# Batches of four expert rows from the first row on, in a fused two-block model kernel on Trainium2

## Chip, cores and metric

The kernel runs as one program on one core of one Trainium2 chip (trn2). The metric is the device time of one execution in microseconds. The kernel before takes 2825.83 us, the median of 3 runs (2824.25 to 2826.1).

## What is computed

The reference is two transformer blocks in float32 over 512 tokens of width 1,024. What bears on this case is the last layer of the second block, a mixture of single-row experts (`peer`). Each token has 8 heads; each head scores 2 x 128 keys, takes the 16 best of each half, the 16 best of their 256 sums, and so names 16 experts out of 16,384. Cut to that:

```python
q = (hn @ w_q).reshape(B, T, PEER_HEADS, 2, PEER_HALF)
s = jnp.einsum('bthpd,hpkd->bthpk', q, sub_keys)
s_top, i_top = lax.top_k(s, PEER_TOPK)
cand = s_top[..., 0, :, None] + s_top[..., 1, None, :]
best, pos = lax.top_k(cand.reshape(B, T, PEER_HEADS, n_cand), PEER_TOPK)
gates = jax.nn.softmax(best, axis=-1)
...
u = u_emb[ec]
a = jax.nn.gelu(jnp.einsum('nd,nkd->nk', xc, u))
return jnp.einsum('nk,nkd->nd', gc * a, v_emb[ec])
```

So each token needs 128 rows of `u_emb` and the same 128 rows of `v_emb`, each of 1,024 floats.

## The kernel before, in words

The program writes one stream of instructions for each engine by hand, with semaphores between them. The first 1,490 us are the other layers; the last 1,330 us are the expert layer, and the change lies wholly in it.

The 512 tokens are four tiles of 128. A tile and a head make an *item* (`ITEMS` = 32), and its 16 chosen experts per token make 16 *rows* (`N_ROWS` = 512). A row is one gather: for each of 128 tokens, on its own partition, 2,048 floats, u and v of its expert side by side (`in_peer_uv`). Rows go through a ring of buffers. `row_place` gives row i its buffer: eight places for rows below 104, ten for rows 104 to 183, fourteen afterwards, since further places are free only when weights and keys are no longer needed. `ROW_BEFORE` is the row that had the place last.

Each engine has its part in a row:

- **GpSimd** (L2113) issues the gather, as soon as the item's indices are there (`idx_ready`) and the row before in that place has been read (`row_used`). It goes through the rows in order.
- **VectorE** (`dots`, L1977) waits for the row and forms its dot product with the token, into one column of `DOTS`.
- **ScalarE** (`activate`, L1432) applies the Gelu to the columns of a whole batch, when the last dot of the batch is done.
- **VectorE** (`weigh`, L1986) multiplies them by the gates of the batch.
- **ScalarE** (`diagonals`, L1441) makes of each column a diagonal 128 x 128 matrix, in four buffers.
- **TensorE** (`weighted_rows`, L1112) multiplies diagonal and v, in two halves of 512 columns (four MATMUL instructions for a row in the trace), adds them up in PSUM, and signals `row_used` for the row.

`BATCHES` sets how many rows share one Gelu, one `weigh` and one turn of the loops: two for rows 0 to 159 (items 0 to 9, eight batches each), four for the others (four batches each). `ITEM_BATCHES[n]` lists the batches of item n.

The rest of the work stands in the order written out in the loops over items and batches:

- On VectorE, between `dots(b)` and `weigh(b)`, a quarter of the selection for the item after next: `best_keys` for either half of the keys, `best_pairs`, `experts` (L1917 to L1962). `steps_at` says behind which batches: 1, 3, 5 and 7 of an item's eight, or 0 to 3 of its four.
- On TensorE, during the items 0 to 9 (`QUERY_ITEMS`), the query projections of heads 3 to 7: sixteen steps for a head, one behind each batch (`query_steps`, L1078), and `key_scores` (L1094) behind batch 3 of each second item.
- On ScalarE the copies of their results out of PSUM (`query_out`, `scores_out`, both at L1147) and the exponentials of the softmax (`topk_exp`, L1425) behind fixed batches.

SyncE loads the weights of the projections as their slots in a ring of three come free, the last blocks during the items 0 to 9.

Of the kernel before, what the change touches and what calls it, by code (L numbers as in the profile page):

```python
# [30 lines left out]
ITEMS = 32  # L31
N_ROWS = 16 * ITEMS
QUERY_ITEMS = 10
BATCHES = [range(i, i + 2) for i in range(0, 16 * QUERY_ITEMS, 2)] + [range(i, i + 4) for i in range(16 * QUERY_ITEMS, N_ROWS, 4)]
ITEM_BATCHES = [[b for b, rows_ in enumerate(BATCHES) if rows_[0] // 16 == n] for n in range(ITEMS)]

ITEM_TILE = [n % 2 if n < 16 else n // 8 for n in range(ITEMS)]
# [65 lines left out]
def build(nc, a, out):  # L103
# [8 lines left out]
    with ctx:  # L112
# [210 lines left out]
        def bank(j, n=512, lo=0, p0=0, p1=P):  # L323
            return psum[p0:p1, j[0] * 512 + lo:j[0] * 512 + lo + n]

        def claim(pe, j):

            if j[1] > 1:
                pe.wait_ge(bank_free[j[0]], j[1] - 1)

        def done(ins, j):
            ins.then_inc(bank_full[j[0]], 1)

        def full(eng, j):

            eng.wait_ge(bank_full[j[0]], j[1])
# [174 lines left out]
        def _(pe):  # L511
            mm = nc.tensor.matmul

            def weights(name, i):

                b = first_block[name] + i
                slot = BLOCK_SLOT[b]
                pe.wait_ge(w_full[slot], 16 * BLOCK_SLOT[:b + 1].count(slot))
                return wring[:, slot, :, :, :]
# [32 lines left out]
            def release_block(job):  # L552

                pe.wait_ge(bank_full[job[0]], job[1])
                pe.sem_inc(S["w_used"], 1)
# [512 lines left out]
            def query_steps(h, first, last):  # L1068

                w = weights("peer_q", h // 2)  # L1070
                for n in range(first, last):
                    p, k = divmod(n, KC)
                    j = j_pq[h][p]
                    if k == 0:
                        claim(pe, j)
                    if (h, p) == (0, 0):
                        pe.wait_ge(S["h_ready"], 32 + k + 1)
                    ins = mm(bank(j), w[:, 2 * (h % 2) + p, k, :], H[:, k, 0:L], start=(k == 0), stop=(k == KC - 1))  # L1078
                    if k == KC - 1:
                        done(ins, j)  # L1080
                if last == 2 * KC and h % 2 == 1:
                    release_block(j_pq[h][1])
# [4 lines left out]
            def key_scores(h):  # L1087
                read_out(pe, j_pq[h])
                for q in range(2):
                    j = j_sc[h][q]  # L1090
                    claim(pe, j)
                    for m in range(4):
                        t, p = 2 * q + m // 2, m % 2
                        ins = mm(bank(j, P, m * P), PQ[:, 2 * (h % 2) + p, t * P:(t + 1) * P], SUBK[:, 2 * h + p, :],  # L1094
                                 start=True, stop=True)
                    done(ins, j)


            def weighted_rows(b):

                for i in BATCHES[b]:
                    n, e = divmod(i, 16)
                    t = ITEM_TILE[n]
                    first = n == TILE_FIRST[t] and e == 0
                    last = n == TILE_LAST[t] and e == 15
                    if first:
                        for q in range(2):
                            claim(pe, j_y[t][q])
                    pe.wait_ge(row_full[ROW_PLACE[i]], 16 * ROW_USE[i])
                    pe.wait_ge(S["diag_ready"], i + 1)  # L1110
                    for q in range(2):
                        ins = mm(bank(j_y[t][q]), DIAG[i % 4], ROW[ROW_PLACE[i]][:, D + 512 * q:D + 512 * q + 512],  # L1112
                                 start=first, stop=last)
                        if last:
                            done(ins, j_y[t][q])
                    if last:
                        pe.wait_ge(bank_full[j_y[t][1][0]], j_y[t][1][1])
                        pe.sem_inc(S["row_used"], 1)
                    else:
                        ins.then_inc(S["row_used"], 1)  # L1120
# [10 lines left out]
            for n in range(ITEMS):  # L1131
                for q, b in enumerate(ITEM_BATCHES[n]):
                    weighted_rows(b)
                    if n <= QUERY_ITEMS and n % 2 == 0 and q == 3:
                        key_scores(n // 2 + 2)
                    if n < QUERY_ITEMS:
                        k = 8 * (n % 2) + q
                        query_steps(3 + n // 2, k, k + 1)


        @block.scalar
        def _(act):
# [270 lines left out]
            def query_out(h, p):  # L1413
                copy_out(j_pq[h][p], PQ[:, 2 * (h % 2) + p, :])
# [8 lines left out]
            def topk_exp(n):  # L1423
                act.wait_ge(S["topk_max"], n + 1)
                fn(gexp[:, :], best[:, :], ACT.Exp, bias=nbest[:, :], accum_out=gsum[:, :]).then_inc(S["topk_exp"], 1)  # L1425

            def activate(b):

                rows_ = BATCHES[b]
                act.wait_ge(S["u_dotted"], rows_[-1] + 1)  # L1430
                x = DOTS[:, rows_[0]:rows_[-1] + 1]
                fn(x, x, ACT.Gelu_apprx_tanh).then_inc(S["gelu_done"], 1)  # L1432

            def diagonals(b):

                act.wait_ge(S["wgt_ready"], b + 1)
                for i in BATCHES[b]:
                    if i >= 4:
# [4 lines left out]
            def square(t):  # L1443

                act.wait_ge(S["y_free"], t + 1)
                fn(JUNK[:, :], HTT[:, t, :], ACT.Square, accum_out=fsq[:, t:t + 1]).then_inc(S["fin_sq"], 1)
                act.wait_ge(S["fin_sq"], t + 1)

            def roots(first, last):
                fn(frt[:, first:last], fsq[:, first:last], ACT.Sqrt, bias=eps_col[:, :], scale=1.0 / D)\  # L1450
                    .then_inc(S["fin_sqrt"], 1)
# [11 lines left out]
            for n in range(ITEMS):  # L1463
                for q, b in enumerate(ITEM_BATCHES[n]):
                    if (n, q) == (28, 0):
                        for t in range(3):
                            square(t)
                        roots(0, 3)
                    if (n, q) == (0, 0):
                        query_out(2, 1)  # L1470
                    activate(b)
                    if n + 2 < ITEMS and q == (5 if n < QUERY_ITEMS else 2):
                        topk_exp(n + 2)
                    diagonals(b)
                    if n < QUERY_ITEMS and n % 2 == 1 and q == 1:
                        h = 3 + n // 2
                        full(act, j_sc[h - 2][1])
                        query_out(h, 0)
                    if 2 <= n <= QUERY_ITEMS and n % 2 == 0 and q == 1:
                        query_out(2 + n // 2, 1)  # L1480
                    if n < QUERY_ITEMS and n % 2 == 0 and q == 5:
                        scores_out(n // 2 + 2)
                    if n == QUERY_ITEMS + 1 and q == 0:
                        scores_out(7)
# [5 lines left out]
        def _(dve):  # L1490
# [48 lines left out]
            for t in range(6):  # L1539
                for h in range(4):  # L1540
                    i = 4 * t + h
# [8 lines left out]
            for i in range(8):  # L1550
                g, s = divmod(i, 2)
                lo, n = SEGS[s]
# [4 lines left out]
            for i in range(8):  # L1557
                g, s = divmod(i, 2)
                lo, n = SEGS[s]
# [13 lines left out]
            for i in range(8):  # L1573
                h, s = divmod(i, 2)
                lo, n = SEGS[s]
# [271 lines left out]
            for i in range(64):  # L1847
# [16 lines left out]
                if 6 <= i < 6 + KC:  # L1864
                    k = i - 6
# [106 lines left out]
            def dots(b):  # L1972

                for i in BATCHES[b]:
                    dve.wait_ge(row_full[ROW_PLACE[i]], 16 * ROW_USE[i])
# [4 lines left out]
            def weigh(b):  # L1980

                i, k = BATCHES[b][0], len(BATCHES[b])
                n, e = divmod(i, 16)
# [25 lines left out]
            select(1)  # L2009
            read_out(dve, j_th + j_tx)  # L2010
            for n in range(ITEMS):
                steps_at = (1, 3, 5, 7) if n < QUERY_ITEMS else (0, 1, 2, 3)
                for q, b in enumerate(ITEM_BATCHES[n]):
                    dots(b)
                    if n + 2 < ITEMS and q in steps_at:
                        step = steps_at.index(q)
                        if step < 2:
                            best_keys(n + 2, step)
                        elif step == 2:
                            best_pairs(n + 2)  # L2020
                        else:
                            experts(n + 2)
                    weigh(b)
                    if q == 1 and n - 1 in TILE_LAST:
                        add_y(ITEM_TILE[n - 1])
                    if n == 28 and q == 3:
                        dve.wait_ge(S["fin_loaded"], 16)
                        finish(0, 0, 3)
# [226 lines left out]
```

## Time and profile before

| what | value |
|---|---|
| median of 3 runs | 2825.83 us |
| the profiled execution, its time | 2824.21 us |
| the profiled execution, its span from first to last instruction | 2822.4 us |
| TensorE's mean granted clock, as a share of full speed | 0.957 |
| busy: TensorE matmuls, VectorE, ScalarE, GpSimd | 2475.7, 1411.2, 647.6, 622.6 us |
| moved by DMA | 648.73 MB, of it 552.21 MB in the queue of the gathers |

Times in the profile are microseconds from the start of the span. PE is TensorE, DVE VectorE, ACT ScalarE, POOL GpSimd, SP SyncE; L1112 is line 1112 of the kernel. In a line of the timeline the columns are start, duration, engine, line and operation, output and input, count, and in brackets how long the engine had been idle before and what ended that. A piece of the chain that ended last is start, duration and what; one named "DMA arena<-in_peer_uv" runs from the start of a gather on GpSimd to its landing. A window's columns are named with its group; the granted clock is 1.00 at 2.4 GHz and 0.50 at 1.2 GHz, and a value between is a mean over the window. A busy TensorE is not TensorE at its peak, since the ends of matmuls are modelled.

### The profile page before, as it was taken

What the parts mean: (1) busy time and instruction counts of PE and PEld (TensorE: products, weight loads), DVE (VectorE), ACT (ScalarE), POOL (GpSimd) and SP (SyncE); (2) the same over time, 40 slices, a digit from 0 to 9 for tenths busy, and PEclk for the clock granted to TensorE, in tenths of its full rate; (3) what the DMA queues carried; (4) which work ended last, traced back from release to release, by engine and by line L of the source; (5) the groups of instructions that cost most, each with busy time, mean ns of one, the idle gap of its engine ahead of it and who ended that gap; (6) DMA issues with size and microseconds to landing.
All of it is one profiled execution on the core that took longest, in us unless ns stands there. A gap on an engine that the chain in (4) does not pass through costs nothing.

```text
span 2822.4 us, 22388 instructions
## 1 busy us (share of the span) xinstructions
PE 2475.7 (88%) x7438; PEld 1193.7 (42%) x7438; DVE 1411.2 (50%) x3662; ACT 647.6 (23%) x1528; POOL 622.6 (22%) x559
## 2 busy tenths in 40 slices
PE   6999999999999999999999898987777777777776
PEld 2456554436544555544644333433333333333332
DVE  0010221136332755411217677777777777777774
ACT  2000012116211133411322222222222222122311
POOL 0002000010000000000003454444444444444442
PEclk8999999999989979999999999999999999999999
DMA  7103241100101200012108999999999999999995
GB/s 314 60 30 113 110 174 57 67 0 1 67 30 63 105 1 30 30 60 90 45 30 337 421 408 421 421 421 410 422 421 421 421 422 421 422 421 421 419 418 246
DMA packets 83233, 648.73 MB, mean 230 GB/s; under 512 B 9346, under 2 KB 9634, under 8 KB 11058
## 3 DMA queue, kind: packets, MB, share of 16 engines
q0 software_dynamic: 75776, 552.21, 47.3%
q1 hardware_dynamic: 7346, 95.11, 8.9%
q8 instruction: 61, 1.00, 0.2%
q14 instruction: 50, 0.41, 0.0%
HBM read 645.19 MB, written 2.10 MB: 229 GB/s over the span
## 4 chain that ended last, share of the span: by engine, by line
PE 59%; DMA 29%; DVE 8%; issue 2%; ACT 2%; POOL 1%; SPq 0%; ACTq 0%; DVEq 0%; POOLq 0%; PEldq 0%
DMA arena<-in_peer_uv,newton 27%; PE psum L528 23%; PE psum L1112 10%; PE psum L604 3%; PE psum L1078 2%; DVE arena L1977 2%; PE psum L897 2%; PE psum L914 2%; PE psum L584 1%; PE psum L931 1%; PE psum L561 1%; PE psum L701 1%; PE psum L751 1%; PE psum L944 1%; PE psum L539 1%
## 5 line engine op out<-in xcount | busy, mean ns | idle before, releaser
L1112 PE MATMUL psum<-arena 128*128 128x512 f32 x2048 | 976.3, 630 | 255.8 <-ACT arena L1441 254.8
L1977 DVE CUSTOM_DVE_ANT_0 arena<-arena 128x1024 f32<-128x1024 f32 x512 | 621.5, 1224 | 311.7 <-DMA arena<-in_peer_uv,newton 307.7
L2113 POOL DMA_INDIRECT arena<-in_peer_uv,newton x512 | 584.1, 1141 | 805.4 <-PE psum L1112 666.3
L1112 PEld LDWEIGHTS psum<-arena 128*128 128x128 f32 x2048 | 403.2, 202 | 819.9 <-issue 819.6
L528 PE MATMUL psum<-arena 128*128 128x512 f32 (+3 forms) x1696 | 663.9, 551 | 16.4 <-DVE arena L1630 4.6
L528 PEld LDWEIGHTS psum<-arena 128*128 128x128 f32 (+1 forms) x1696 | 319.2, 189 | 355.8 <-issue 343.2
L1147 ACT ACTIVATE arena<-psum 128x512 f32<-128x512 f32 (+9 forms) x335 | 176.4, 541 | 807.3 <-PE psum L528 363.7
L1441 ACT ACTIVATE arena<-ident,newton 128x128 f32<-128x128 f32 x512 | 168.5, 392 | 246.6 <-DVE newton L1986 242.4
L1432 ACT ACTIVATE arena<-arena 128x4 f32<-128x4 f32 (+1 forms) x168 | 34.4, 205 | 710.1 <-DVE arena L1977 710.1
L1078 PE MATMUL psum<-arena 128*128 128x512 f32 x256 | 123.7, 593 | 1.4 <-DVE arena L1630 1.1
L604 PE MATMUL psum<-arena 128*128 128x512 f32 x192 | 85.6, 608 | 12.8 <-DVE arena L1525 12.5
L1694 DVE TENSOR_REDUCE small<-psum 128x1 f32<-128x768 f32 (+1 forms) x48 | 37.5, 780 | 112.1 <-PE psum L1011 73.7
L2038 POOL DMA_DIRECT2D arena<-in_sub_keys x1 | 0.5, 530 | 412.2 <-PE psum L1031 412.2
L1780 DVE SCALAR_TENSOR_TENSOR arena<-arena,vec 128x512 f32<-128x512 f32 x120 | 82.2, 742 | 0.0
L1835 DVE CUSTOM_DVE_ANT_0 arena<-psum,arena 128x128 f32<-128x128 f32 (+3 forms) x64 | 31.4, 491 | 99.2 <-PE psum L897 99.1
L1607 DVE TENSOR_SCALAR newton<-psum 128x512 f32<-128x512 f32 (+1 forms) x11 | 6.8, 617 | 135.1 <-PE psum L681 108.4
L1078 PEld LDWEIGHTS psum<-arena 128*128 128x128 f32 x256 | 47.9, 190 | 59.3 <-issue 58.3
L604 PEld LDWEIGHTS psum<-arena 128*128 128x128 f32 x192 | 37.4, 196 | 60.2 <-issue 59.2
L897 PE MATMUL psum<-arena 64*128 64x128 f32 (+3 forms) x128 | 57.9, 540 | 2.4 <-DVE small L1835 2.1
L539 PE MATMUL psum<-arena,small 128*2 128x256 f32 x384 | 45.5, 391 | 15.1 <-DMA arena<-in_weights 13.7
L914 PE MATMUL psum<-arena 128*64 128x128 f32 x320 | 53.7, 305 | 0.0
L2076 POOL COPY arena<-arena 32x768 f32<-32x768 f32 x8 | 7.1, 935 | 210.3 <-DVE arena L1680 210.3
(266 smaller groups left out, 1992.3 us busy)
## 6 DMA issues: line engine op xcount, KB each, us to landing
arena<-in_weights SPq DMA_DIRECT2D x44, 2048.0 KB, 8.7
arena<-in_peer_uv,newton POOLq DMA_INDIRECT x512, 20.7
arena<-in_xin POOLq DMA_DIRECT2D x1, 3072.0 KB, 17.1
arena<-in_dft_l POOLq DMA_DIRECT2D x1, 2048.0 KB, 15.1
arena<-in_cmp_w POOLq DMA_DIRECT2D x1, 2048.0 KB, 7.6
out<-arena SPq DMA_DIRECT2D x4, 512.0 KB, 9.1
arena<-in_pool_band POOLq DMA_DIRECT2D x1, 1280.0 KB, 6.0
arena<-in_fnet_w POOLq DMA_DIRECT2D x1, 1024.0 KB, 21.9
```

The source lines that it names most:

```text
L528: ins = mm(bank(j, n, p1=m), w[:, k, 0:m], src[:, k, lo:lo + n], start=(k == 0), stop=(k == kc - 1))
L539: ins = mm(bank(jobs[b], 256, 256 * half, 64 * half, 64 * half + 2), cond[:, k, :], w[:, 2 * half:2 * half + 2, k, :], start=(k == 0), sto ...
L604: ins = mm(bank(j), H[:, k, t * P:(t + 1) * P], w[:, :, k, :], start=(k == 0), stop=(k == KC - 1))
L897: done(mm(bank(j, n), q, src[r:r + 64, 0:n], start=True, stop=True), j)
L914: ins = mm(bank(jo, P, qt * P, p0=64 * g, p1=64 * g + 64), VSW[:, kt, P * br + 64 * g:P * br + 64 * g + 64], PT2[:, i % 4, kt * P:(kt + 1) ...
L1078: ins = mm(bank(j), w[:, 2 * (h % 2) + p, k, :], H[:, k, 0:L], start=(k == 0), stop=(k == KC - 1))
L1112: ins = mm(bank(j_y[t][q]), DIAG[i % 4], ROW[ROW_PLACE[i]][:, D + 512 * q:D + 512 * q + 512], start=first, stop=last)
L1147: ins = fn(dst, bank(j, n, lo, p0, p1), func)
L1441: fn(DIAG[i % 4], ident[:, :], ACT.Copy, scale=GATES[:, n, e:e + 1]).then_inc(S["diag_ready"], 1)
L1780: ins = v.scalar_tensor_tensor(out=CACC[:, c, :], in0=src, scalar=w, in1=CACC[:, c, :], op0=ALU.mult, op1=ALU.add)
L1977: v.tensor_tensor_reduce(out=u, in0=u, in1=HNT[:, ITEM_TILE[i // 16], :], scale=1.0, scalar=0.0, op0=ALU.mult, op1=ALU.add, accum_out=DOTS ...
L2113: g.indirect_dma_start(out=ROW[ROW_PLACE[i]][:, :], out_offset=None, in_=a["peer_uv"], in_offset=bass.IndirectOffsetOnAxis(ap=IDX[:, n, e: ...
```

## The change

All 512 rows go in batches of four. The places in the order that were counted in batches of two are counted anew: `steps_at` is (0, 1, 2, 3) for all items, so that in items 0 to 9 a selection step stands behind each batch of four; `key_scores` stands behind batch 1 in place of 3; two projection steps stand behind each batch in place of one; `topk_exp` and `scores_out` stand behind batch 2 in place of 5, `query_out` behind batch 0 in place of 1. The buffers, `row_place`, the gathers and the rows' order stay as they are.

```diff
--- before.py
+++ after.py
@@ -31,7 +31,7 @@
 ITEMS = 32
 N_ROWS = 16 * ITEMS
 QUERY_ITEMS = 10
-BATCHES = [range(i, i + 2) for i in range(0, 16 * QUERY_ITEMS, 2)] + [range(i, i + 4) for i in range(16 * QUERY_ITEMS, N_ROWS, 4)]
+BATCHES = [range(i, i + 4) for i in range(0, N_ROWS, 4)]
 ITEM_BATCHES = [[b for b, rows_ in enumerate(BATCHES) if rows_[0] // 16 == n] for n in range(ITEMS)]
 
 ITEM_TILE = [n % 2 if n < 16 else n // 8 for n in range(ITEMS)]
@@ -1131,11 +1131,11 @@
             for n in range(ITEMS):
                 for q, b in enumerate(ITEM_BATCHES[n]):
                     weighted_rows(b)
-                    if n <= QUERY_ITEMS and n % 2 == 0 and q == 3:
+                    if n <= QUERY_ITEMS and n % 2 == 0 and q == 1:
                         key_scores(n // 2 + 2)
                     if n < QUERY_ITEMS:
-                        k = 8 * (n % 2) + q
-                        query_steps(3 + n // 2, k, k + 1)
+                        k = 8 * (n % 2) + 2 * q
+                        query_steps(3 + n // 2, k, k + 2)
 
 
         @block.scalar
@@ -1469,16 +1469,16 @@
                     if (n, q) == (0, 0):
                         query_out(2, 1)
                     activate(b)
-                    if n + 2 < ITEMS and q == (5 if n < QUERY_ITEMS else 2):
+                    if n + 2 < ITEMS and q == 2:
                         topk_exp(n + 2)
                     diagonals(b)
-                    if n < QUERY_ITEMS and n % 2 == 1 and q == 1:
+                    if n < QUERY_ITEMS and n % 2 == 1 and q == 0:
                         h = 3 + n // 2
                         full(act, j_sc[h - 2][1])
                         query_out(h, 0)
-                    if 2 <= n <= QUERY_ITEMS and n % 2 == 0 and q == 1:
+                    if 2 <= n <= QUERY_ITEMS and n % 2 == 0 and q == 0:
                         query_out(2 + n // 2, 1)
-                    if n < QUERY_ITEMS and n % 2 == 0 and q == 5:
+                    if n < QUERY_ITEMS and n % 2 == 0 and q == 2:
                         scores_out(n // 2 + 2)
                     if n == QUERY_ITEMS + 1 and q == 0:
                         scores_out(7)
@@ -2009,7 +2009,7 @@
             select(1)
             read_out(dve, j_th + j_tx)
             for n in range(ITEMS):
-                steps_at = (1, 3, 5, 7) if n < QUERY_ITEMS else (0, 1, 2, 3)
+                steps_at = (0, 1, 2, 3)
                 for q, b in enumerate(ITEM_BATCHES[n]):
                     dots(b)
                     if n + 2 < ITEMS and q in steps_at:
```

## Rows read from the trace of the kernel before

**Rows 1.** The page's head and slices of the span: DMA share in tenths, GB/s
```profile
span 2822.4 us, 22388 instructions
...
DMA  7103241100101200012108999999999999999995
...
GB/s 314 60 30 113 110 174 57 67 0 1 67 30 63 105 1 30 30 60 90 45 30 337 421 408 421 421 421 410 422 421 421 421 422 421 422 421 421 419 418 246
```

**Rows 2.** Windows: us, busy by engine, granted clock, DMA share, GB/s
```profile
1640.00:1860.00 220.00, 197.40 (x481) 86.78 (x480) 163.89 (x449) 59.16 (x162) 102.19 (x90) 0.99 1.01 421
...
2020.00:2800.00 780.00, 594.33 (x1230) 246.22 (x1229) 562.39 (x1444) 174.34 (x466) 342.27 (x301) 0.93 1.00 416
```

**Rows 3.** GpSimd's waits over the span: total us, times, longest
```profile
POOL arena L2113 <- PE psum L1112: 666.3, 418, 15.2
```

**Rows 4.** Chain that ended last, batches of two: start us, us, what
```profile
1698.05 11.62 DMA arena<-in_peer_uv,newton
...
1719.50 10.07 DMA arena<-in_peer_uv,newton
```

**Rows 5.** The same chain, batches of four, 2,196 to 2,312 us
```profile
2196.25 18.67 DMA arena<-in_peer_uv,newton
...
2219.22 5.37 PE psum L1112 x8
...
2224.85 20.87 DMA arena<-in_peer_uv,newton
...
2249.66 3.69 PE psum L1112 x8
...
2253.61 21.92 DMA arena<-in_peer_uv,newton
...
2280.95 5.22 PE psum L1112 x8
...
2286.43 19.87 DMA arena<-in_peer_uv,newton
...
2311.46 3.69 PE psum L1112 x8
```

**Rows 6.** Timeline, batches of four: gather, matmuls, gather
```profile
2223.13 0.95 POOL L2113 DMA_INDIRECT arena<-in_peer_uv,newton  x1 [4.88 <-PE psum L1112]
...
2230.75 7.10 PE L1112 MATMUL psum<-arena 128*128 128x512 f32 x16 [2.75 <-ACT arena L1441]
...
2232.98 0.95 POOL L2113 DMA_INDIRECT arena<-in_peer_uv,newton  x1 [3.75 <-PE psum L1112]
```

**Rows 7.** Timeline: the first gather; windows: the 5 us behind its start
```profile
1491.27 1.02 POOL L2113 DMA_INDIRECT arena<-in_peer_uv,newton  x1 [97.44 <-DVE newton L1959]
...
1491.00:1496.00 5.00, 4.70 (x12) 1.96 (x11) 4.59 (x22) 0.60 (x1) 3.82 (x4) 1.00 0.59 205
```

**Rows 8.** Windows and timeline around 1,625 us; landings of the gathers from 1,624 to 1,633
```profile
1620.00:1640.00 20.00, 20.00 (x56) 9.48 (x55) 15.63 (x42) 7.40 (x18) 11.45 (x9) 1.00 0.94 371
...
1625.00:1626.00 1.00, 1.00 (x4) 0.41 (x3) 0.21 (x2) 0.99 (x2) 1.00 (x1) 1.00 0.32 131
...
1628.59 1.96 POOL L2113 DMA_INDIRECT arena<-in_peer_uv,newton  x1 [0.30 <-issue]
...
DMA to landing us min/median/max: 7.7/7.9/8.0
```

**Rows 9.** Timeline of the first batch
```profile
1505.11 1.23 DVE L1977 CUSTOM_DVE_ANT_0 arena<-arena 128x1024 f32<-128x1024 f32 x1 [1.82 <-DMA arena<-in_peer_uv,newton]
...
1512.74 5.31 PE L1112 MATMUL psum<-arena 128*128 128x512 f32 x8 [2.92 <-ACT arena L1441]
...
1516.61 1.91 POOL L2113 DMA_INDIRECT arena<-in_peer_uv,newton  x1 [15.22 <-PE psum L1112]
```

**Rows 10.** Lines, 1,640 to 1,860 us: count, busy us, mean ns, idle before
```profile
L1078 PE MATMUL psum<-arena 128*128 128x512 f32 x86 | 43.9, 592 | 0.0
...
L1432 ACT ACTIVATE arena<-arena 128x2 f32<-128x2 f32 x44 | 9.0, 204 | 108.8 <-DVE arena L1977 108.8
```

## The prediction

> **What bounds the kernel now.** I read the slices of the span first [rows 1]. From slice 22 on, about 1,490 us, the share of the 16 DMA engines is 9 to the end at some 420 GB/s: this is the stage of the 512 expert rows, and it is bound by their transfers. A gather brings 128 x 2,048 floats, 1.05 MB; at the 421 GB/s of the stretch 1,640 to 1,860 us [rows 2] that is 2.49 us for each row, so four rows take 9.96 us, eight 19.9, an item of sixteen 39.8. Whatever lets these engines idle is lost for good, since nothing later is faster. Whatever doesn't, costs nothing.
>
> What starts a gather is seen in GpSimd's waits [rows 3]: 666 us, 418 times, for TensorE's matmul at L1112, the last reader of a buffer. The first 104 rows share eight buffers, rows 104 to 183 ten, the later ones fourteen (`row_place`). So there is a loop: row lands, dot product, softmax step, weights, diagonal, matmul, release, next gather, transfer. The question of this case is whether the loop closes before the DMA engines run out of queued rows.
>
> The chain that ended last shows the slack of the pairs [rows 4]: gather to landing takes 11.62 us in one turn and 10.07 in another. That is queueing as well as transfer; a gather issued later would land at the same time, down to the time that it needs by itself.
>
> **The change, part by part.**
>
> *The loop with four.* The kernel before already runs batches of four from row 160 on, so its parts are in the trace. In `dots`, step, `weigh` on VectorE one selection step stands between the last row's dot and the weights of the whole batch. From the landing of the fourth row to the first matmul [rows 5]: 2249.66 - (2224.85 + 20.87) = 3.94 us with the first step (`best_keys` 0), 4.30 with the second, 5.16 with `best_pairs`, 5.42 with `experts`. From there to the gather that reuses the first row's buffer: 2232.98 - 2230.75 = 2.23 us [rows 6]. Landing to reissue is thus 6.17, 6.53, 7.39 and 7.65 us.
>
> With eight places and batches of four, the first row of a batch is replaced by the first row of the batch after next, which is due five rows after the fourth one landed, at 5 x 2.49 = 12.45 us. What is left for the gather itself is 12.45 less the above: 6.28, 5.92, 5.06 and 4.80 us. The pairs had 10 to 11.6: the first row of a four now waits for two more rows to land, and the rows that in a pair had no step ahead of their weights now have one.
>
> *What a gather needs when nothing is queued.* The trace has no clean row for it, so I bound it. From below: the very first gather starts at 1491.27, and in 1,491 to 1,496 us 205 GB/s x 5 us = 1.03 MB have moved [rows 7]; the row can't land before some 4.8 us. From above: around 1,625 us the DMA share falls to 0.32, so the queue was nearly empty, and the gathers issued there take 7.7 to 8.0 us [rows 8]; one of them spent 1.96 us on GpSimd where 0.95 is usual [rows 6, 8], so a usual one would take about 6.7. I take 6.5, nearer to the second row since it is a landing and the first only bytes moved. (The Trainium skill, page DMA: Bandwidth & Descriptors, section Anatomy of one DMA — SWDGE (gpsimd) path, gives such a transfer about 2.0 us plus its bytes at 436 GB/s; an estimate from it for 1.05 MB is 4.4 us, by which every gather would still be in time and the sum would hold only the first batch's delay. The 7.7 us does not agree, though it counts from the gather's start.)
>
> *The sum.* At 6.5 us the four steps are late by 0.22, 0.58, 1.44 and 1.70 us. Alternate batches use alternate halves of the eight places, so there are two loops: batches 0 and 2 of an item (0.22 + 1.44 = 1.66 us) and batches 1 and 3 (0.58 + 1.70 = 2.28). Rows land in one order, so the slower loop sets both: 2.3 us per item. The places released by rows 0 to 95 are refilled under this rule, six items; I count 5.5, as the first cycle starts from eight queued rows: 5.5 x 2.28 = 12.5 us. At 4.8 us it is 0; at 7.7 it is 5.5 x (1.78 + 2.90) = 25.7.
>
> *The first batch.* Before, the matmuls of rows 0 and 1 start at 1512.74 and row 8 is gathered at 1516.61; row 1's dot starts at 1505.11, as the row lands [rows 9]. Row 3 lands two rows later, at about 1,510.1, and with the first step's 3.94 us the matmuls start at 1,514.0, or 1.3 us later. That is the upper end; the lower is 0, since rows 0 to 7 are still landing then. I take 1.
>
> *From row 104 on.* Ten places give 2 x 2.49 = 4.98 us more: 9.8 us even behind `experts`. That covers 7.7; cost nothing, gain nothing. With that cover gone it would be the same 2 us per item for 3.5 items.
>
> *TensorE.* Two projection steps behind each four are as many as one behind each pair. Per batch: 7.10 us for four rows [rows 6] and two steps of 43.9 / 86 x 2 = 1.02 each [rows 10], 9.1 us, beneath 9.96. `key_scores` (16 short matmuls, once in two items) falls behind the second batch, whose successor starts late anyway behind `best_pairs`, so I cost it at nothing; with that pause gone it would delay one release in two items. But TensorE now waits once per four rows instead of often and briefly. Its clock matters: in 1,640 to 1,860 us it was granted 0.99, in 2,020 to 2,800, with batches of four and no projections, 0.93 [rows 2], that is, it falls there from 2.4 to 1.2 GHz now and then. Such a fall at a batch's start costs 3.91 - 2.23 = 1.68 us in the loop (2223.13 less the start at 2219.22) [rows 5, 6]. TensorE's share would be (4 x 9.1 + 1) / 42.1 = 0.89, by 0.90 (197.4 of 220) in the pair stretch and 0.76 in the later one [rows 2]; the first is nearer, so I take one or two falls, 2.5 us, with 0 and 19 (one at each of 11 batches) as ends.
>
> *Spared and moved work.* 40 Gelus of 0.20 us on ScalarE [rows 10] and 40 multiplies of the weights on VectorE go: 8 and 7 us of engines that wait for landings; nothing. `query_out`, `scores_out`, `topk_exp` and the steps of VectorE keep their rows or move by two, and each is needed at the earliest an item later or at the same place in the order. GpSimd's and SyncE's instructions are the same; only their releases come later. The last weight block is loaded after the same rows.
>
> Together 12.5 + 1 + 2.5 = 16 us, on 2824.21 of the profiled execution: 2840.2. The median shown is 1.6 above it, so 2842.
>
> **The rivals.**
>
> *The gathers keep up (not slower).* If an unqueued gather needs at most some 5 us, all four steps close in time and only the first batch's 1 us is left: 2827. For it: the 4.8 us at which the first row's bytes had moved, and gaps of one loop can hide in the other. Against it: the 7.7 us. It decides at a gather time of 4.8 to 5.3. The page's rule above is this rival. Chance 0.20.
>
> *The clock falls with every batch.* The longer pause behind each four lets TensorE's clock fall at the start of nearly every batch of the governing loop: 11 x 1.68 = 18.5 us more in place of 2.5, 2858. For it: 0.93 in the later stage. Against it: the 0.89 share. (The Trainium skill, page TensorE: Matmul & The Clock Gate, section Part 1, calls the throttled state the default, which activity releases; the two stretches agree, 0.99 at the busier and 0.93 at the less busy.) Chance 0.18.
>
> *A gain.* The pairs themselves let the DMA engines idle around 1,625 us: 371 GB/s in place of 421 over 20 us are 2.4 us [rows 2, 8]. If fours avoided that and as much again elsewhere, 2821, not yet over 0.2%. Chance 0.02 that more than that is found.
>
> **How the numbers follow.** The main case, loss in the eight-place loop with a 6.5 us gather, has 0.60 and gives 2842; its own range is 2832 to 2852. 0.2% is 5.65 us, about what a measurement of this kernel can tell from no change: 2820 to 2831.5 counts as same. The range reaches down to the case that keeps up, 2827, and up to 2862 (25.7 for the slow gather, 1.3, and some falls of the clock). Faster 0.02, same 0.20, slower 0.78.
>
> **What would show it.** In the changed profile: between some 1,525 and 1,780 us a DMA share that dips once per batch and some 405 GB/s instead of 421; gathers there with 6 to 8 us to landing instead of 10 to 12; the chain alternating gather, landing, step, diagonal, matmul with the four steps' times above; from row 104 on 421 GB/s again; TensorE's granted clock near 0.97. I am wrong if the DMA share stays at 1 in that stretch (the gather needs less than I took), if the clock's falls carry most of the loss, or if the dips go on after row 104.

## The result, and the profile after

The changed kernel takes 2855.04 us (median of 4 runs, 2848.37 to 2861.55) where the kernel before takes 2825.04: 30 us more, a ratio of 1.0107 with a 95% interval of 1.0083 to 1.0132. The profiled execution took 2855.9 us, with a span of 2854.1.

Single runs of one kernel lie up to 13 us apart (2814 to 2827 us in a set of 17 of the kernel before). In the profiles, part of such a difference lies ahead of the first gather, which starts at 1,483 to 1,485 us in three of them and at 1,490 to 1,494 in the others. The profiles are therefore also compared by the time from the first gather to the end of the span: 2822.4 - 1491.3 = 1331.1 us before, 2854.1 - 1492.6 = 1361.5 after. The loss is in that part whole: 30.4 us. This is one execution of each kernel.

The slices of the changed kernel's span, which answer to [rows 1], with the granted clock in tenths on top:

```profile
PEclk8999999999989988999999999999999899999998
DMA  7103231100102200012119999999999999999995
GB/s 310 59 30 122 114 163 59 59 0 1 66 30 92 74 1 30 30 62 86 55 40 369 378 365 363 417 421 419 422 421 421 421 421 421 421 421 421 420 418 245
```

Slices 22 to 25 (counted from one), from about 1,500 to 1,780 us, move 363 to 378 GB/s; those behind them, but for the last, move 417 to 422. The windows of the same kernel say it more sharply (they answer to [rows 2]: us, busy by engine, granted clock, DMA share, GB/s):

```profile
1540.00:1780.00 240.00, 201.13 (x444) 87.25 (x445) 154.00 (x399) 52.37 (x136) 87.19 (x82) 0.92 0.92 365
1820.00:1900.00 80.00, 72.06 (x177) 31.68 (x176) 59.19 (x157) 19.92 (x53) 36.61 (x33) 1.00 1.01 421
2050.00:2800.00 750.00, 573.09 (x1185) 236.70 (x1184) 547.16 (x1415) 169.87 (x451) 343.03 (x296) 0.93 1.01 421
```

The kernel before, in nearly the same stretch:

```profile
1540.00:1760.00 220.00, 194.34 (x462) 84.70 (x462) 161.81 (x436) 59.52 (x160) 98.06 (x86) 0.98 1.01 417
```

In 1,540 to 1,780 the DMA engines move 365 GB/s, where before they moved 417, so (1 - 365/417) x 240 = 30 us are lost there. Idle engines alone would make (1 - 0.92/1.01) x 240 = 21 us of it; the rest is that they also move less while they are busy. Behind the stretch, with ten places and still with batches of four and projections, the share is 1.01 at once. Row 103, the last with eight places, lands 32 us later than before, counted from the first gather, and the end comes 30.4 later: nothing more is lost, and some 2 us are given back.

The chain that ended last, in the changed kernel from 1,632 to 1,774 us (start us, us, what; [rows 4] before):

```profile
1632.59 9.50 DMA arena<-in_peer_uv,newton
1642.11 1.23 DVE arena L1977 x2
1647.51 8.65 PE psum L1112 x16
1656.41 9.33 DMA arena<-in_peer_uv,newton
1665.77 1.23 DVE arena L1977 x2
1670.04 8.82 PE psum L1112 x16
1679.12 9.34 DMA arena<-in_peer_uv,newton
...
1693.87 8.82 PE psum L1112 x16
1702.95 9.35 DMA arena<-in_peer_uv,newton
...
1716.60 9.92 PE psum L1112 x16
...
1737.16 10.39 DMA arena<-in_peer_uv,newton
...
1751.50 7.12 PE psum L1112 x16
...
1758.88 9.49 DMA arena<-in_peer_uv,newton
...
1773.29 5.38 PE psum L1112 x8
```

Here the loop stands written out. It goes through the fourth row of a batch: gathered at 1632.59, landed 9.50 us later, matmuls at 1647.51 (5.42 us after the landing, `experts`), all 16 of them, and at 1656.41 the gather that takes its place. One turn is 1656.41 - 1632.59 = 23.8 us for eight rows, which the DMA engines could move in 19.9. From landing to matmul the turns read 5.42, 4.30 (1670.04 - 1665.74), 5.41, 4.30: batches 3 and 1 of an item in alternation, the loop that the prediction named as the slower one. Near the end the chain changes to the other one, with 3.95 and 4.92 us. The x16 that take 8.65 to 9.92 us, where 7.12 is the time at full clock, are those behind a fall of TensorE's clock.

How the rows of one batch come back, in the changed kernel's timeline:

```profile
1590.37 0.94 POOL L2113 DMA_INDIRECT arena<-in_peer_uv,newton  x1 [9.53 <-PE psum L1112]
...
1591.62 1.60 POOL L2113 DMA_INDIRECT arena<-in_peer_uv,newton  x1 [0.30 <-PE psum L1112]
1593.53 0.94 POOL L2113 DMA_INDIRECT arena<-in_peer_uv,newton  x1 [0.30 <-issue]
...
1596.08 1.22 DVE L1977 CUSTOM_DVE_ANT_0 arena<-arena 128x1024 f32<-128x1024 f32 x1
...
1599.38 1.23 DVE L1977 CUSTOM_DVE_ANT_0 arena<-arena 128x1024 f32<-128x1024 f32 x1 [2.08 <-DMA arena<-in_peer_uv,newton]
...
1601.81 1.23 DVE L1977 CUSTOM_DVE_ANT_0 arena<-arena 128x1024 f32<-128x1024 f32 x1 [1.20 <-DMA arena<-in_peer_uv,newton]
```

The three gathers are those of the first three rows of a batch, and the three dots are theirs. The first dot did not wait for its row: the row gathered at 1590.37 was there by 1596.08, within 5.7 us. The second waited for the row gathered at 1591.62, the third for that gathered at 1593.53: 7.76 and 8.28 us from gather to dot, with one and two other gathers under way at their issue. The prediction had reckoned with 6.5 for the first row, and had not asked what the others need.

### The profile page after: what moved, and what is told of

Its sections match the earlier page's. It is cut to its first block, busy times and chain, and to the rows that moved or that the text cites. A ratio compares the mean times of both kernels' runs of the same rounds, so it can differ in the third digit from the quotient of the medians.

```text
span 2854.1 us, 22269 instructions
## 1 busy us (share of the span) xinstructions
PE 2491.3 (87%) x7438; PEld 1198.3 (42%) x7438; DVE 1407.7 (49%) x3622; ACT 635.2 (22%) x1488; POOL 617.9 (22%) x559
## 4 chain that ended last, share of the span: by engine, by line
PE 55%; DMA 31%; DVE 9%; issue 2%; ACT 2%; POOL 1%; SPq 0%; ACTq 0%; DVEq 0%; POOLq 0%; PEldq 0%
DMA arena<-in_peer_uv,newton 29%; PE psum L528 23%; PE psum L1112 9%; PE psum L604 3%; DVE arena L1977 2%; PE psum L897 2%; PE psum L914 2%; DMA arena<-in_weights 1%; PE psum L584 1%; PE psum L931 1%; POOL arena L2113 1%; PE psum L751 1%; PE psum L944 1%; PE psum L701 1%; PE psum L561 1%
## 5 line engine op out<-in xcount | busy, mean ns | idle before, releaser
L1432 ACT ACTIVATE arena<-arena 128x4 f32<-128x4 f32 x128 | 26.3, 205 | 757.8 <-DVE arena L1977 757.8
```

## The experiments

Each ratio stands against the runs of the kernel before beside it on the same chip; the last column is the time from the first gather to the end in the one profiled execution.

| kernel | median us (before beside it) | ratio, 95% interval | first gather to end |
|---|---|---|---|
| before | | | 1331.1 |
| changed | 2855.04 (2825.04) | 1.0107, 1.0083 to 1.0132 | 1361.5 |
| pairs to row 111 | 2823.18 (2824.45) | 1.0003, 0.9988 to 1.0018 | 1330.2 |
| fours to row 111 | 2854.74 (2824.45) | 1.0126, 1.0100 to 1.0151 | 1360.7 |
| fours, weights first | 2827.96 (2824.45) | 1.0033, 1.0017 to 1.0048 | 1334.7 |
| fours, clock held up | 2853.40 (2824.45) | 1.0127, 1.0109 to 1.0145 | 1358.6 |
| fours, long steps moved | 2839.73 (2824.84) | 1.0052, 1.0035 to 1.0069 | 1346.1 |
| fours, short steps moved | 2839.13 (2824.84) | 1.0052, 1.0032 to 1.0072 | 1350.2 |
| pairs, six places | 2872.69 (2824.84) | 1.0160, 1.0141 to 1.0178 | 1380.7 |
| pairs, projections bunched | 2817.04 (2824.84) | 0.9985, 0.9966 to 1.0005 | 1328.9 |
| fours, weights first, clock held up | 2842.07 (2823.20) | 1.0070, 1.0047 to 1.0092 | 1350.3 |
| pairs, weights first | 2822.72 (2823.20) | 1.0002, 0.9991 to 1.0014 | 1330.0 |

**Where in the rows.** Two kernels split the change at row 112, the first multiple of an item behind the eight-place rows. Here the one with pairs ahead; the other has `PAIR_ITEMS = (7, 8, 9)`. The counts of `steps_at`, `query_steps` and the copies follow `PAIR_ITEMS` in both.

```diff
-BATCHES = [range(i, i + 4) for i in range(0, N_ROWS, 4)]
+PAIR_ITEMS = (0, 1, 2, 3, 4, 5, 6)
+BATCHES = [range(i, i + k) for n in range(ITEMS) for k in ((2 if n in PAIR_ITEMS else 4),) for i in range(16 * n, 16 * n + 16, k)]
```

> Batches of two for items 0 to 6 (rows 0 to 111), of four from item 7 on. Theory S (short loop): the loss arises where four rows share eight places, rows 0 to 103, so this kernel is back at the kernel before, ratio 0.999 to 1.001, with 420 GB/s between 1,640 and 1,780 us. Rival O (the order of the moved steps, or the batches in rows 112 to 159, cost something by themselves): about a third of the 30 us stays, some 2835 us.

> The reverse: batches of four for items 0 to 6, of two for items 7 to 9. Theory S: all of the loss is there, 2848 to 2861 us as in the changed kernel, and the DMA share is 1 from row 104 on. Rival O: some 2845, ten less than the changed kernel.

Pairs there: nothing is lost. Fours there and pairs behind: all is lost. So the loss needs fours among the rows with eight places, and rows 112 to 159 cost nothing either way. The window of the second kernel, beside the 417 before, shows the DMA engines short of work just as in the changed one:

```profile
1540.00:1760.00 220.00, 183.70 (x415) 79.31 (x414) 141.07 (x369) 47.09 (x125) 85.97 (x76) 0.93 0.94 367
```

**The step out of the loop.** In items 0 to 9 the weights are formed ahead of the selection step, and the softmax exponential stands behind the diagonals (the second edit, on ScalarE, is not printed).

```diff
                     dots(b)
+                    if n < QUERY_ITEMS:
+                        weigh(b)
                     if n + 2 < ITEMS and q in steps_at:
...
-                    weigh(b)
+                    if n >= QUERY_ITEMS:
+                        weigh(b)
```

> The changed kernel with the weights of a batch formed ahead of the selection step in items 0 to 9 (and the softmax exponential behind the diagonals), so the step is out of the loop: landing of the fourth row to reissue falls from 6.2 to 7.7 us to about 4.6, which leaves 7.8 us for a gather. Theory S: even with a fall of TensorE's clock (1.7 us) a gather of 6 us is in time, the DMA share is 1, and the time is 2823 to 2829 us. Rival C (the loss is made by the falls of the clock behind each pause, not by the length of the loop): the pauses stay, twelve or so falls stay in rows 0 to 103, and half or more of the loss stays, 2840 or more.

Of 30.4 us 3.6 are left. In the chain of this kernel (the gather's piece, then the batch's matmuls) a landing at 1631.98 + 11.67 = 1643.65 is followed by matmuls at 1645.92, 2.27 us in place of 3.9 to 5.4; with the 2.23 of [rows 6] the reissue comes 4.5 us after the landing. The gathers on this chain take 10 to 12 us again, which means that they queue. No run separates the two edits.

```profile
1631.98 11.67 DMA arena<-in_peer_uv,newton
1645.92 5.40 PE psum L1112 x12
1653.48 10.04 DMA arena<-in_peer_uv,newton
```

**The clock.** Two matmuls by a matrix of zeros add nothing to the sums, but halve TensorE's pause in items 0 to 6 (the matrix and its filling are not printed):

```diff
                         query_steps(3 + n // 2, k, k + 2)
+                        if n < 7:
+                            pe.wait_ge(S["u_dotted"], BATCHES[b + 1][-1] + 1)
+                            for _ in range(2):
+                                mm(bank(j_y[ITEM_TILE[n]][0]), zeros[:, :], H[:, 0, 0:L], start=False, stop=False)
```

> The changed kernel with two extra matmuls by a matrix of zeros behind the projection steps of items 0 to 6, held until the next batch's last dot is done, so that TensorE's pause is cut in two and its clock stays up (the sums don't change). Rival C: with the granted clock at 0.98 or more between 1,540 and 1,780 us the loss is gone but for 4 us, 2825 to 2830. Theory S: the steps best_pairs and experts still reissue too late for a gather of 5.5 to 6 us, so 10 to 18 us stay, 2836 to 2844, and the DMA share still dips about twice per item.

Both were wrong. The clock was held, as this kernel's window shows, and the loss stayed:

```profile
1540.00:1760.00 220.00, 206.40 (x494) 90.40 (x493) 142.00 (x369) 47.70 (x127) 88.00 (x76) 0.98 0.97 374
```

0.98 in place of 0.92, and 1358.6 in place of 1361.5 us: the falls are worth some 3 us of 30 by the profiles, and nothing by the ratios (1.0127, where the changed kernel has 1.0107 and fours to row 111 have 1.0126). And theory S, with a gather of 5.5 to 6 us, had allowed only 10 to 18. Its chain shows what was wrong with it:

```profile
1649.17 7.12 PE psum L1113 x16
1656.54 9.74 DMA arena<-in_peer_uv,newton
1670.58 7.12 PE psum L1113 x16
1677.96 10.23 DMA arena<-in_peer_uv,newton
...
1722.03 10.60 DMA arena<-in_peer_uv,newton
1738.05 7.12 PE psum L1113 x16
1745.43 9.76 DMA arena<-in_peer_uv,newton
```

Every batch takes 7.12 us, landing to matmul is 4.30 (1670.58 - 1666.28) and 5.42 as forecast, yet a turn is still 21.4 us (1656.54 to 1677.96) and 23.4 (1722.03 to 1745.43). The fourth row's gather, some five microseconds behind the first's, takes 9.7 to 10.6 us here and, on the part of the chain up to 1,712 us, 9.3 to 9.5 in the changed kernel. Where the matmuls come sooner the gather takes longer, which would give back part of what the clock won; no run shows this by itself.

**What a gather needs.** In the kernel before, GpSimd is held back so that at most one, two, three or four gathers are under way, for 64 rows each, in a stretch with fourteen places:

```diff
+                if 208 <= i < 464:
+                    j = i - (1 + (i - 208) // 64)
+                    pool.wait_ge(row_full[ROW_PLACE[j]], 16 * ROW_USE[j])
                 g.indirect_dma_start(out=ROW[ROW_PLACE[i]][:, :], out_offset=None, in_=a["peer_uv"],
```

> The kernel before, with GpSimd held back in rows 208 to 463 (fourteen places): a gather is issued only when the row one, two, three or four before it has landed, 64 rows each, so one, two, three or four gathers are under way at most. Theory S7 (a gather needs 7.7 us): 7.7, 3.9, 2.6 and 2.49 us per row, so 333, 87, 5 and 0 us more, some 3,250 us. Theory S5 (a gather needs 5.5 us, and what the change lost came from something else): 5.6, 2.8, 2.49 and 2.49 us per row, 199 and 20 us more, some 3,045 us.

A single run gave 3173.68 us, between the two. Windows in each of the four stretches:

```profile
2040.00:2440.00 400.00, 137.74 (x239) 56.14 (x237) 113.21 (x289) 31.14 (x84) 77.58 (x60) 0.67 0.46 156
2470.00:2660.00 190.00, 127.50 (x224) 51.86 (x222) 102.05 (x268) 28.39 (x78) 73.35 (x55) 0.79 0.85 303
2690.00:2850.00 160.00, 116.52 (x225) 47.93 (x223) 102.16 (x271) 29.24 (x81) 71.64 (x56) 0.86 0.97 365
2872.00:3015.00 143.00, 108.85 (x226) 45.23 (x227) 106.46 (x282) 37.16 (x95) 68.89 (x58) 0.93 1.01 420
```

and the gathers of the same stretches, from issue to landing, in the same order:

```profile
DMA to landing us min/median/max: 5.6/5.9/6.2
...
DMA to landing us min/median/max: 5.8/5.9/6.5
...
DMA to landing us min/median/max: 6.8/8.1/8.8
...
DMA to landing us min/median/max: 6.7/9.2/9.8
```

So a gather alone, or with one other under way, takes 5.9 us; with two others 8.1, though three gathers of 8.1 us plus the wait for a landing still leave the DMA engines short: 365 GB/s, or 2.87 us per row. Of the numbers tried, only four under way give 420. There is no single figure of the kind that the prediction used.

The trace of the changed kernel agrees. Of its rows 8 to 103, the 15 that were issued with one other under way took 5.9 us from their start to the last event of their landing (median), the 30 with two others 7.9. Of the 24 first rows of a batch nine had one other under way, ten had two and five had three; they took 5.3 to 10.4 us, median 7.0.

**Does the length of the loop set the loss in proportion?** If so, each step behind the weights gives back its own part. Two kernels move `best_pairs` and `experts` alone (first diff, with the exponential behind the diagonals), or the two `best_keys` alone (second).

```diff
+                    if n < QUERY_ITEMS and q in (2, 3):
+                        weigh(b)
...
-                    weigh(b)
+                    if not (n < QUERY_ITEMS and q in (2, 3)):
+                        weigh(b)
```

```diff
+                    if n < QUERY_ITEMS and q in (0, 1):
+                        weigh(b)
...
-                    weigh(b)
+                    if not (n < QUERY_ITEMS and q in (0, 1)):
+                        weigh(b)
```

> The changed kernel with only the two long steps (best_pairs and experts) behind the weights; the two best_keys steps still stand ahead of them. Theory S with a gather that needs 7.7 us when little is queued: batches 2 and 3 of an item reissue 4.5 to 5.0 us after the landing and are early by about 0.2, batches 0 and 1 stay late by 1.4 and 1.8, so the slower loop loses some 1.5 us per item, 8 to 11 us in all: ratio 1.003 to 1.005 of the kernel before. Rival G (gather of 5.5 us, the loss is made by something else that comes once per batch of four): more than 20 us stay.

> The counterpart: the two best_keys steps behind the weights, best_pairs and experts ahead of them. Theory S: batches 2 and 3 stay late by 2.6 and 2.9 us, the others are early by 0.2, some 2.7 us per item, 14 to 18 us in all: ratio 1.005 to 1.0065, so more than with the long ones moved and about half of the change's loss. Rival G: more than 20 us stay, as in the other.

```profile
1540.00:1760.00 220.00, 187.61 (x436) 81.44 (x435) 150.42 (x394) 50.29 (x131) 93.45 (x82) 0.96 0.97 391
1540.00:1760.00 220.00, 186.42 (x423) 80.60 (x422) 145.50 (x380) 47.91 (x126) 88.25 (x78) 0.93 0.95 383
```

By the time from the first gather, 15.0 and 19.1 us are left of 30.4, and the windows (long steps moved, then short) show 391 and 383 GB/s, between 417 before and 365 in the changed kernel. So each kind of step gives back a part, and rival G's more than 20 in both does not hold. The order that theory S expected stands in the profiles only: the medians don't tell the two apart (15 and 14 us).

The 8 to 11 us expected with the long steps moved were too small; the 14 to 18 with the short ones hold by the medians and are just exceeded by the profile. Worked out after the fact, with 8.1 us for the gather in the prediction's sum, 4.35 us remain from landing to reissue. Batches 1 and 3 are then late by 2.18 and 3.30 with their steps, 0.15 without (4.5 us). That is 5.5 x (2.18 + 0.15) = 12.8 with the long steps moved, 5.5 x (0.15 + 3.30) = 19.0 with the short ones, 5.5 x 5.48 = 30.1 for the change itself, 5.5 x 0.30 = 1.7 with both moved. Measured: 15.0, 19.1, 30.4, 3.6. The agreement is closer than its grounds: 8.1 was picked once the losses were known, and the first rows of the changed kernel, which the sum is about, took 7.0 at the median. With 7.0 the four steps are late by 0.72, 1.08, 1.94 and 2.20 us, and the change itself comes to 5.5 x (1.08 + 2.20) = 18.0.

**Is it the four at all?** The kernel before with batches of two, and six places in place of eight for the first 104 rows:

```diff
-        return i % 8
+        return i % 6
```

> The kernel before, batches of two, with six places in place of eight for rows 0 to 103. Theory S (too little queued behind a batch, whatever its size): the row that takes a released place is again due 12.4 us after the batch's last landing; half of the batches hold a step and are late by 1.4 to 2.9 us, the others early by 0.5, and the three loops share them, so 12 to 20 us are lost: ratio 1.004 to 1.007. Rival B (the batch of four itself: four rows released in one burst, long pauses of TensorE): no loss, ratio below 1.002.

49.6 us more: too few rows queued behind a batch cost time with pairs as with fours, and rival B, which expected no loss here, falls. Its window:

```profile
1540.00:1760.00 220.00, 184.46 (x403) 79.59 (x402) 139.05 (x377) 51.84 (x140) 84.23 (x74) 0.91 0.93 360
```

The size, though, is two and a half times the upper end that was expected. The clock is down to 0.91 here too, and three loops share one TensorE; what part each has was not separated, and it stays open.

**The moved projections.** In the kernel before, two steps behind each second pair:

```diff
-                        query_steps(3 + n // 2, k, k + 1)
+                        if q % 2 == 1:
+                            query_steps(3 + n // 2, k - 1, k + 1)
```

> The kernel before with the projections as in the changed one: two steps behind each second batch of two, none behind the others. Theory S: the matmuls of the next batch come 0.9 us later once per four rows where 3 to 5 us are spare: no loss, ratio 0.999 to 1.001. Rival O (the moved projections cost TensorE's time or its clock): 5 us or more, ratio above 1.002.

No loss, as theory S expected: 0.9985 with an interval that holds 1. Rival O falls.

**Two combinations.** Weights first and the zero matmuls together; and weights first with the pairs of before.

> The changed kernel with weights ahead of the steps and with the zero matmuls that hold TensorE's clock up. Theory S: with the step out of the loop nothing is late any more, with or without falls of the clock, so like the weights-first kernel without the zero matmuls it comes within 5 us of the kernel before, 2820 to 2830. If the 3 to 4 us that the weights-first kernel still lost were those of the clock, it equals the kernel before.

> The kernel before, batches of two, with weights ahead of the steps in items 0 to 9. Theory S: the loop of the pairs has 3 to 5 us to spare anyway, the DMA engines are busy, so nothing or the 2.4 us of the one dip around 1,625 us come back: ratio 0.998 to 1.0005.

The first was a miss of the design: 2842 us, where 2820 to 2830 were expected. With the weights first, the matmuls follow the last dot by about a microsecond, and the zero matmuls that wait for that dot stand in their way, as the timeline of that kernel shows:

```profile
1695.88 1.88 PE L1143 MATMUL psum<-arena,zeros 128*128 128x512 f32 x4
1696.09 1.28 ACT L1446 ACTIVATE arena<-ident,newton 128x128 f32<-128x128 f32 x4 [0.23 <-DVE newton L1995]
1697.60 7.03 PE L1113 MATMUL psum<-arena 128*128 128x512 f32 x16
```

The first diagonal (0.41 us by the chain of [rows 5]'s stretch) is ready near 1,696.5, but the matmuls start at 1697.60. An added microsecond in the loop brought back half of the loss (1350.3 - 1334.7 = 15.6 us). What made the 3.6 us that remained in the weights-first kernel, the clock or something else, therefore stays open. The second combination is the kernel before to within its interval: the DMA engines were busy already. No version beat the kernel before by more than its interval.

## Why the prediction came out as it did

The direction, the place and the kind of loop were right: moving the steps out of it gave back 27 of 30 us. The size was not: 16 us were forecast and 30 measured. The sum followed only the first row of a batch, with one gather time for all situations, and that is where it came out too small.

- **What bounds the stage**: right. The 30 us are what the DMA engines failed to move in rows 8 to 103, and only some 2 us come back later. Idle engines are about two thirds of it.
- **Landing to reissue**: right. 3.94 to 5.42 us from landing to matmul were taken from batches of four with fourteen places, and 3.95 to 5.42 stand in the chain with eight. From there to the reissue, 2.23 us taken, it was 2.15 to 2.73 in batches in which the clock did not fall and 2.95 to 4.36 in the others.
- **The slower of two loops sets the pace, per item**: right for most of the stretch, by the alternation of 5.42 and 4.30 us in the chain.
- **What a gather needs, 6.5 us**: the term that was mis-sized. The row of 7.7 to 8.0 us was read as one of a nearly empty queue, but the gather of 1628.59 in it was issued while those of 1624.49 and 1626.33 were still under way. Measured, a gather needs 5.9 us with at most one other under way and 8.1 with two others. The first rows of the fours, at a median of 7.0, turn the 12.5 us of that term into 18.0.
- **The other rows of a batch**: a path that the prediction put at nothing. Its sum ends with the first row's gather, but the chain that ended last goes through the fourth: all 16 matmuls of its batch (7.12 us, or 8.65 to 9.92 behind a fall of the clock, in place of the 2.23 to the first release), then, on most of the chain, a gather of 9.3 to 9.5 us, as three others are under way. Two turns of that loop took 23.8 and 22.7 us (1632.59 to 1656.41 to 1679.12), where the DMA engines could do with 19.9 each: at that pace 6.7 us are lost per item, in place of 2.3. How the 30 us divide between the gather's time, the first row and the fourth is not separated by these runs.
- **The rule weighed there**: The Trainium skill, page DMA: Bandwidth & Descriptors, section Anatomy of one DMA — SWDGE (gpsimd) path, gives a transfer about 2.0 us plus its bytes at 436 GB/s; an estimate from it is 4.4 us for a row, by which the gathers would have kept up. The traces do not agree: a gather alone took 5.9 us from its start on GpSimd, and one with two others under way 8.1. The rival "the gathers keep up" falls by the measured loss of 30 us.
- **The first batch**: 1.3 us worked out and 1 taken. Row 8 is gathered 1519.45 - 1492.62 = 26.8 us after the first gather, before 1516.61 - 1491.27 = 25.3: 1.5 more. But with less queued its gather takes 5.9 us in place of 8.6, so it lands no later and the term came out at nothing.
- **From row 104 on**: right, 421 GB/s.
- **TensorE's clock**: wrong in the number of falls, and right in the cost by luck. One or two falls were taken; eleven of the 24 batches of rows 0 to 95 took 8.6 to 9.9 us for their 16 matmuls in place of 7.0 to 7.1, as many as the rival had counted, and 0.92 was granted in the stretch, where the prediction looked for near 0.97. Yet by the kernel that holds the clock up they cost some 3 us, near the 2.5 of the sum and far from the rival's 18.5. The share of 0.89 from which falls were judged unlikely was in fact 201.13 / 240 = 0.84.
- **Spared and moved work**: right, nothing; 40 Gelus and 40 multiplies less did not show, nor did the projections in twos.

## What to carry to other kernels

A larger batch over a ring of buffers takes its extra rows out of the queue: count how long the last row of a batch takes from landing to the first release, and what is then still queued, in time, must cover a whole transfer from issue to landing. Then count the same for the last release of the batch. Price that transfer as it is with others under way, not alone, and if no row of the trace shows it, measure it by holding the issue back to one, two, three at a time. Work that nobody in the loop needs goes behind the hand-over, not ahead of it: two moved calls gave back 27 of 30 us here.

## What the runs showed of the hardware

One gather of 1.05 MB under way at a time moved 156 GB/s, two 303, three 365, four 420: the second almost doubles the rate, and the third adds much less. A gather's time from issue to landing rises from 5.9 to 8.1 us with the third. The busy share of the DMA engines is 0.97 by then although they move only 365 of 420 GB/s, so that share alone hides the loss.

TensorE's granted clock fell from 2.4 to 1.2 GHz again and again in the changed kernel's rows with eight places, where it pauses once per batch (0.92 in 1,540 to 1,780 us), and hardly at all with shorter pauses before (0.98). Yet holding it at 0.98 changed the time by some 3 us. The gathers on the chain behind a fall landed in 9.3 to 9.5 us, those with the clock held in 9.7 to 10.6, which fits this and does not prove it.
